# Decode keys of a paged attention step: from matmul transposes of whole pages to VectorE block transposes of quarter pages

## The chip, the core and the metric

The kernel runs on one core of one Trainium2 chip. The metric is the device time of one execution in microseconds. A core has five engines that each work through their own list of instructions and wait for one another by semaphores: TensorE (PE, with the weight load PEld beside it), VectorE (DVE), ScalarE (ACT), GpSimd (POOL) and SyncE (SP), which here does nothing but issue transfers. Sixteen DMA engines move the data.

## What is computed

One layer step for a prompt of 512 tokens and, at the same time, eight decode sequences of eight new tokens each, with 2048 tokens of history per sequence in a paged cache (16 pages of 128 tokens, 8 heads of 64). All is float32. A projection splits each token into the inputs of a gated recurrence (branch A) and of a sparse attention (branch B), in which an indexer picks 256 of the 2056 keys. The part that matters here is the decode side of branch B:

```python
def attend_selected(q, kg, vg, valid):
    logits = jnp.einsum('bthd,btkhd->bhtk', q, kg) * (B_DH ** -0.5)
    logits = jnp.where(valid[:, None], logits, -jnp.inf)
    p = jax.nn.softmax(logits, axis=-1)
    return jnp.einsum('bhtk,btkhd->bthd', p, vg)
# then: o_b * silu(g_b), joined with branch A, times w_out, plus ALPHA * x, layer norm
```

The kernel computes the logits of every cached key and adds a large negative bias to those that the indexer did not pick.

## The kernel before

The decode attention is a loop over `NG` = 32 groups (L831 on TensorE, L1294 on ScalarE, L1611 on VectorE). A group is four pages, 512 tokens, of one of the eight sequences. Its keys and its values are 1 MB each, in `k_buf` and `v_buf`, two buffers each.

- **Loads.** SyncE issues the keys (`page_loads`, L333): per page it reads the page number (`value_load`, L335) and issues one transfer of 256 KB, 128 rows of 2 KB (L336). From the third group on it first waits until the group two before has been turned (L484). GpSimd issues the values in the same way (L1979). ScalarE issues the weights `w_f` of the projections that run inside the loop (L1233).
- **Turning the keys.** A logit needs the head dimension on the partitions, and a page arrives with tokens there. `turn_keys` (L714) makes 16 matmul transposes of 128x128 per group into two PSUM banks; VectorE copies two of the four results out (L1519), ScalarE two (L1270), into `kg`.
- **Logits.** One matmul puts the bias in place (`pick`, L735), then four head pairs multiply 512 tokens, each pair on its own 32 partitions of the output (L738). The queries of a sequence lie in `qbd`, zero outside their own head.
- **Softmax and values.** VectorE takes the maximum of 128x512 (L1526), ScalarE the exponential (L1277), TensorE turns it with four transposes (`turn_probs`, L758), VectorE copies it out (L1539), and 16 small matmuls multiply the values (L769). After a sequence's four groups VectorE weighs them together (`gather_out`, L1560 to L1564).
- **Filling.** Between these steps TensorE runs a piece of the remaining projection per group (`unit`, L814, with L793 and L807). VectorE, besides, strikes the largest scores of the prompt's indexer (`strike`, L1604 and L1606), three instructions per group.

The orders are written out by hand. On TensorE a group `n` is: turn half of its keys, half a unit, turn the probabilities of `n - 1`, turn the other half, half a unit, values of `n - 1`, logits of `n`. After the loop come the prompt's attention and the recurrence (from L935), then the output projection and the norm.

Of the kernel before, what the change touches and what calls it, by code (L numbers as in the profile page):

```python
# [45 lines left out]
def shape_constants():  # L46
# [22 lines left out]
    pick = np.zeros((NS, NSEQ, 4, 32), np.float32)  # L69
    for s in range(NSEQ):  # L70
        for qq in range(NNEW):
            for hh in range(2):
                pick[s * NNEW + qq, s, :, hh * NNEW + qq] = 1
    c["pick"] = pick.reshape(NS, NSEQ * P)
# [12 lines left out]
    c["ofseq"] = (np.arange(NS)[:, None] // NNEW == np.arange(NSEQ)[None, :]).astype(np.float32)  # L87
    return c
# [21 lines left out]
def hybrid_step(nc, x_prompt, x_sample, cache_k, cache_v, cache_kidx, state_hgrn, page_table,  # L110
                w_in, hgrn_lb_logits, hgrn_norm_g, idx_norm_g, idx_norm_b, w_out, ln_g, ln_b,
                c_ident, c_rope, c_tri, c_own, c_pick, c_sameq, c_gather, c_levels, c_seqcols, c_ofseq,
# [7 lines left out]
    with ExitStack() as ctx:  # L120
# [14 lines left out]
        pick = sb("pick", [NS, NSEQ * P], BF16)  # L135
# [41 lines left out]
        pick_f = qiT[0:NS, 0:2].rearrange("p c n -> p (c n)")  # L177
# [48 lines left out]
        tr2, tr2_act, tr2_dve = sem("tr2"), sem("tr2_act"), sem("tr2_dve")  # L226
# [27 lines left out]
        NCONST = 4 * 16  # L254
# [14 lines left out]
        TURNS = [("k", 0), ("k", 1), ("q", NT), ("k", 2), ("k", 3), ("k", NT)] + [("q", t) for t in range(NT)]  # L269
        TURN_NO = {x: n for n, x in enumerate(TURNS)}  # L270
        TURN_AT = {NT: TURNS[0:1], 0: TURNS[1:2], 1: TURNS[2:4], 2: TURNS[4:5], 3: TURNS[5:6]}
# [6 lines left out]
        osb = carve(NSEQ * P).rearrange("p (s n) -> p s n", n=P)  # L278
# [3 lines left out]
        probs = [carve(512) for _ in range(2)]  # L282
        pT = [carve(512) for _ in range(2)]
        probs_n, pT_n, acc = carve(P), carve(P), carve(P)
# [4 lines left out]
        qbd = carve(NSEQ * P)  # L289
        assert at[0] <= SCORES  # L290
        at[0] = SCORES
        v_buf = [carve(4 * W2).rearrange("p (g n) -> p g n", n=W2) for _ in range(2)]
        seq = [small[:, a:a + 32] for a in (0, 160)]
# [3 lines left out]
        qbd_v = qbd.rearrange("p (s j n) -> p s j n", s=NSEQ, j=4)  # L297

        spare = wbuf[:, 1].rearrange("p c n -> p (c n)")
        kg = [spare[:, b * 2048:(b + 1) * 2048].rearrange("p (j n) -> p j n", j=4) for b in range(2)]  # L300
# [5 lines left out]
        kg_tr, kg_dve, kg_act = sem("kg_tr"), sem("kg_dve"), sem("kg_act")  # L306
# [3 lines left out]
        qbd_ok, banks_ok = sem("qbd_ok"), sem("banks_ok")  # L310
        FB, KB0, SB0, PTB, OB, MB = 0, 1, 3, 5, 6, 7

        M_S, M_O, M_P = slice(64, 128), slice(128, 256), slice(256, 384)
# [135 lines left out]
        os_tr, os_ev, ma, ma_ev = sem("os_tr"), sem("os_ev"), sem("ma"), sem("ma_ev")  # L449
# [15 lines left out]
        with nc.Block() as block:  # L465
            @block.sync
            def _(sp):
# [5 lines left out]
                for dst, src in ((sameq, c_sameq), (own, c_own), (pick_f, c_pick), (tri, c_tri)):  # L473
                    sp.dma_start(dst[:], src).then_inc(const_in, 16)
# [16 lines left out]
                sp.wait_ge(o_ok, NSEQ)  # L491
# [7 lines left out]
                for c in range(2):  # L499
                    sp.dma_start(wo[c], wo_rows[:, 4 * c:4 * c + 4]).then_inc(wo_in, 16)  # L500
# [55 lines left out]
            def _(pe):  # L556
# [132 lines left out]
                def turn(x, bank):  # L689
# [4 lines left out]
                    pe.wait_ge(tr2_act, min(n, 6))  # L694
# [19 lines left out]
                def turn_keys(n, half):  # L714

                    if half == 0:
                        pe.wait_ge(k_in[n % 2], 64 * (n // 2) + 64)
                    for j in (2 * half, 2 * half + 1):
                        pe.wait_ge((kg_dve, kg_act)[j % 2], 2 * n + j // 2)
                        for i in range(4):  # L720
                            mm = pe.transpose(psum[:, KB0 + j % 2, i * P:(i + 1) * P],  # L721
                                              k_buf[n % 2][:, i, j * P:(j + 1) * P], ident[:])
                        mm.then_inc(kg_tr, 1)

                def queries(s, j):
                    return qbd[:, s * P + 32 * j:s * P + 32 * j + 32]

                def logits(n):
                    s, g = n // 4, n % 4
                    pe.wait_ge(kg_dve, 2 * n + 2)  # L730
                    pe.wait_ge(kg_act, 2 * n + 2)
                    if n >= 2:
                        pe.wait_ge(ex, q_no(n - 2) + 1)
                    bank = psum[:, SB0 + n % 2, :]
                    pe.matmul(bank, pick[:, s * P:(s + 1) * P], bias_s[:, g * 512:(g + 1) * 512], start=True, stop=False,  # L735
                              skip_group_check=True)
                    for j in range(4):
                        mm = pe.matmul(bank[32 * j:32 * j + 32, :], queries(s, j), kg[n % 2][:, j, :],  # L738
                                       start=False, stop=(j == 3), skip_group_check=True)
                    mm.then_inc(qk, 1)  # L740

                def logits_new(s):
                    bank = psum[:, MB, M_S]
                    if s:
                        pe.wait_ge(o_ok, s)
# [1298 lines left out]
```

## Time and profile before

| | us |
|---|---|
| median of three runs | 763.51 |
| lowest and highest | 761.39 and 763.83 |
| the profiled execution, whole | 759.38 |
| its span, first to last instruction | 757.7 |
| TensorE busy in it | 717.0 (95%) |
| VectorE, ScalarE, GpSimd busy | 464.5, 245.0, 202.2 |
| the decode loop in it | about 261 to 533 |

The page cuts the span in 40 slices of 18.9 us; the decode loop is slices 14 to 28. PE, DVE and so on are shares of time in which the engine works, in tenths; the line DMA is the mean share of the 16 DMA engines. In what follows, a row of the timeline is one or several equal instructions merged, with the start and the length of the merged stretch; a row with "SPq" or "POOLq" is an instruction of an engine's sequencer, not counted as busy. A granted clock of 1.00 is TensorE at 2.4 GHz, of 0.5 at 1.2 GHz.

### The profile page before, as it was taken

The page shows a single profiled execution, that of the slowest core. Times are in us where ns is not written, and L with a number is a line of the kernel's source. Part 1 is how long each engine was busy: PE and PEld are TensorE (multiplying, and loading weights), DVE is VectorE, ACT ScalarE, POOL GpSimd, SP SyncE. Part 2 cuts the span into 40 slices and gives each one's busy share as a digit, 9 for nine tenths or more (in the row PEclk, how much of TensorE's full clock was granted, in tenths as well). Part 3 has the DMA queues.
Part 4 walks back from the last instruction along what each step waited for, and adds up shares of the span by engine and source line. Part 5 has one row for each costly group of instructions (what it writes and reads, how often), then busy time and mean ns, then how long its engine had stood idle before and what let it go on. Part 6 is the DMA issues. An engine that isn't in the chain of part 4 may idle for free.

```text
span 757.7 us, 13976 instructions
## 1 busy us (share of the span) xinstructions
PE 717.0 (95%) x4842; PEld 413.8 (55%) x4842; DVE 464.5 (61%) x976; ACT 245.0 (32%) x559; POOL 202.2 (27%) x329
## 2 busy tenths in 40 slices
PE   4987999999999999999999999999999999879994
PEld 3534444444544555677665556777456677754441
DVE  0204279999999865554556555554747676674435
ACT  3203720114667422222222323222743335430000
POOL 1550005015798722222222222222000002650000
PEclk9989999999999999999999999999999999989998
DMA  9930052042130088898887889886200007400611
GB/s 228 293 109 1 2 204 104 34 146 83 62 113 1 29 266 254 284 351 275 262 277 259 254 255 329 294 270 185 82 1 2 1 2 279 112 15 24 198 42 42
DMA packets 60949, 114.12 MB, mean 151 GB/s; under 512 B 8241, under 2 KB 21634, under 8 KB 60882
## 3 DMA queue, kind: packets, MB, share of 16 engines
q1 hardware_dynamic: 29890, 50.37, 21.1%
q0 software_dynamic: 12512, 40.34, 16.2%
q10 hardware_dynamic: 18480, 22.55, 9.1%
q8 instruction: 39, 0.64, 0.3%
q14 instruction: 28, 0.23, 0.1%
HBM read 106.01 MB, written 7.23 MB: 149 GB/s over the span
## 4 chain that ended last, share of the span: by engine, by line
PE 85%; DVE 3%; DMA 3%; ACT 2%; issue 2%; another core or an unknown queue 2%; ACTq 1%; POOL 1%; SPq 0%; DVEq 0%; POOLq 0%
PE banks L547 16%; PE banks L807 12%; PE banks L793 8%; PE banks L721 7%; PE banks L1072 7%; PE banks L769 4%; PE banks L738 4%; PE banks L895 3%; PE banks L882 3%; PE banks L913 2%; PE banks L685 2%; PE banks L758 2%; PE banks L631 2%; DMA arena<-in_x_prompt 2%
## 5 line engine op out<-in xcount | busy, mean ns | idle before, releaser
L547 PE MATMUL banks<-wbuf,xT 128*128 128x512 f32 (+1 forms) x448 | 150.1, 531 | 3.4 <-issue 3.4
L336 POOL DMA_DIRECT2D arena<-in_cache_v x128 | 68.9, 539 | 198.7 <-issue 198.7
L547 PEld LDWEIGHTS banks<-wbuf,xT 128*128 128x128 f32 (+1 forms) x448 | 66.8, 175 | 80.8 <-issue 74.9
L807 PE MATMUL banks<-wbuf,xT 128*128 128x512 f32 (+1 forms) x288 | 105.0, 530 | 0.0
L1526 DVE TENSOR_REDUCE small<-banks 128x1 f32<-128x512 f32 x32 | 22.1, 691 | 93.0 <-PE banks L738 93.0
L1507 DVE MAX8 small<-arena 64x8 f32<-64x2112 f32 x32 | 75.2, 2348 | 1.3
L1509 DVE MATCH_REPLACE8 arena<-small,arena 64x2112 f32<-64x2112 f32 x32 | 74.7, 2334 | 0.0
L721 PE MATMUL banks<-ident,arena 128*128 128x128 f32 x512 | 68.1, 276 | 0.2 <-DMA arena<-in_cache_k 0.2
L721 PEld LDWEIGHTS banks<-ident,arena 128*128 128x128 f32 x512 | 56.4, 141 | 21.6 <-issue 19.8
L793 PE MATMUL banks<-xT,arena 128*128 128x288 f32 x256 | 67.4, 406 | 0.0
L1270 ACT COPY wbuf<-banks 128x512 f32<-128x512 f32 x64 | 37.2, 582 | 70.0 <-PE banks L721 70.0
L807 PEld LDWEIGHTS banks<-wbuf,xT 128*128 128x128 f32 (+1 forms) x288 | 38.5, 172 | 27.8 <-issue 24.9
L1277 ACT ACTIVATE arena<-banks,small 128x512 f32<-128x512 f32 x32 | 22.0, 688 | 95.8 <-DVE small L1526 95.8
L793 PEld LDWEIGHTS banks<-xT,arena 128*128 128x128 f32 x256 | 46.1, 190 | 10.1
L1947 POOL TENSOR_TENSOR late<-late,arena 128x256 f32<-128x256 f32 (+2 forms) x45 | 46.0, 1023 | 6.0 <-ACT arena L1206 0.9
L1519 DVE COPY wbuf<-banks 128x512 f32<-128x512 f32 x64 | 43.5, 679 | 3.0 <-PE banks L721 3.0
L1913 POOL TENSOR_TENSOR arena<-arena,rope 128x64 f32<-128x64 f32 (+4 forms) x60 | 19.2, 350 | 88.9 <-ACT arena L1130 87.5
L1539 DVE COPY arena<-banks 128x512 f32<-128x512 f32 x32 | 22.1, 690 | 26.4 <-PE banks L758 26.4
L769 PEld LDWEIGHTS banks<-arena 128*16 128x16 f32 x1024 | 25.1, 96 | 17.5 <-issue 16.8
L769 PE MATMUL banks<-arena 128*16 128x128 f32 x1024 | 34.1, 274 | 0.0
L738 PE MATMUL banks<-wbuf,arena 128*32 128x512 f32 x256 | 34.1, 605 | 0.0
L1331 ACT ACTIVATE wbuf<-wbuf,small 128x128 f32<-128x128 f32 (+3 forms) x32 | 18.0, 562 | 40.3 <-DVE small L1718 40.3
(250 smaller groups left out, 1031.0 us busy)
## 6 DMA issues: line engine op xcount, KB each, us to landing
arena<-in_cache_k SPq DMA_DIRECT2D x128, 256.0 KB, 3.4
arena<-in_cache_v POOLq DMA_DIRECT2D x128, 256.0 KB, 3.9
wbuf<-in_w_in ACTq DMA_DIRECT2D x8, 2048.0 KB, 11.3
arena<-in_w_in ACTq DMA_DIRECT2D x8, 512.0 KB, 6.3
arena<-in_x_prompt SPq DMA_DIRECT2D x4, 512.0 KB, 4.7
wbuf<-in_w_out SPq DMA_DIRECT2D x1, 2048.0 KB, 8.0
xT<-in_w_out SPq DMA_DIRECT2D x1, 2048.0 KB, 13.1
out<-wbuf SPq DMA_DIRECT2D x1, 2048.0 KB, 9.4
```

The costliest lines, as they stand in the source:

```text
L336: e.dma_start(buf[n % 2][:, i, :], cache[bass.ds(pg, 1), 0].rearrange("a p h d -> p (a h d)")).then_inc(arrived[n % 2], 16)
L547: mm = pe.matmul(psum[a * NS:a * NS + ROWS[t], n % PB, 0:w // split], xT[:, c, t * P:t * P + ROWS[t]], wbuf[:, WB[g], c, a * w // split:(a ...
L721: mm = pe.transpose(psum[:, KB0 + j % 2, i * P:(i + 1) * P], k_buf[n % 2][:, i, j * P:(j + 1) * P], ident[:])
L738: mm = pe.matmul(bank[32 * j:32 * j + 32, :], queries(s, j), kg[n % 2][:, j, :], start=False, stop=(j == 3), skip_group_check=True)
L769: mm = pe.matmul(psum[32 * j:32 * j + 16, OB, g * P:(g + 1) * P], pT[n % 2][:, i * P + 32 * j:i * P + 32 * j + 16], v_buf[n % 2][:, i, j * ...
L793: mm = pe.matmul(psum[:, FB, 0:HALF], w_f[m % 2][:, c, :], xT[:, c, half * HALF:(half + 1) * HALF], start=(c == 0), stop=(c == KC - 1), sk ...
L807: mm = pe.matmul(psum[a * NS:a * NS + ROWS[t], bank, 0:512 // split], xT[:, c, t * P:t * P + ROWS[t]], wbuf[:, WB[g], c, a * 512 // split: ...
L1072: mm = pe.matmul(psum[:, YB + m % 4, :], mix(c, t), wo[c // 4][:, c % 4, a * 512:(a + 1) * 512], start=(c == 0), stop=(c == KC - 1))
L1507: nc.vector.max(best[0:NS, 0, :], S).then_inc(topk, 1)
L1509: nc.vector.match_replace(S, best[0:NS, 0, :], S, TAKEN).then_inc(topk, 1)
L1519: nc.vector.tensor_copy(kg[n % 2][:, j, :], psum[:, KB0, :]).then_inc(kg_dve, 1)
L1947: nc.gpsimd.tensor_tensor(SP[b], SP[b], src, ALU.add).then_inc(pacc, 1)
```

## The change

The keys are no longer turned by TensorE. VectorE turns them with its transpose, which works on blocks of 32x32 (`turn_keys` on VectorE: two instructions of 128x1024 per group). For that, a page is loaded in four transfers instead of one. Each takes 32 tokens: the partition is the head pair (four) times the token (32), and each partition gets 512 bytes, the two heads of a pair. After the transposes, partition `32 * pair + c` holds element `c` of a 32-element quarter of the pair's 128, for all tokens. So the logits of all four pairs come from one matmul with block-diagonal queries, once for each of the four quarters; the tokens of a group are split in two halves of 256, which lie on the upper and lower 64 partitions of the output. Maximum, exponential and turned probabilities shrink from 128x512 to 128x256; the maximum and the sum of a row must now be joined across the two halves (`across`). The copy of the turned probabilities moves from VectorE to ScalarE.

The new tokens' queries and keys are brought into the same layout by 16 small transfers inside SBUF (`qst`, `kst`) and three more transposes, and TensorE no longer turns them. Outputs are turned back inside the loop, one sequence at a time (`turn_out`, `decoded_out`), which puts the head elements of branch B in another order; gates and the lower half of `w_out` are laid out to match, the latter in four transfers instead of one.

```diff
-        def page_loads(e, cache, buf, arrived, n):
+        def key_pages(e, n):
             for i in range(4):
                 pg = e.value_load(pages[0:1, 4 * n + i:4 * n + i + 1], min_val=0, max_val=NPAGES - 1)
-                e.dma_start(buf[n % 2][:, i, :],
-                            cache[bass.ds(pg, 1), 0].rearrange("a p h d -> p (a h d)")).then_inc(arrived[n % 2], 16)
+                for t in range(4):
+                    e.dma_start(k_buf[n % 2][:, i, t * P:(t + 1) * P],
+                                cache_k[bass.ds(pg, 1), 0].rearrange("z (t c) (a h) d -> t a c (z h d)", t=4, a=4)[t]
+                                ).then_inc(k_in[n % 2], 16)
...
-                for n in range(NG):
-                    if n >= 2:
-                        sp.wait_ge(kg_tr, 4 * (n - 1))
-                    page_loads(sp, cache_k, k_buf, k_in, n)
+                key_pages(sp, 0)
+                key_pages(sp, 1)
+                sp.wait_ge(roped, ROPED_Q[NT])
+                for dst, src in ((qst, q_tok), (kst, k_tok)):
+                    for t in range(2):
+                        for a in range(4):
+                            sp.dma_start(dst[32 * a:32 * a + 32, t * P:(t + 1) * P],
+                                         src[32 * t:32 * t + 32, NT, a * P:(a + 1) * P]).then_inc(new_in, 16)
+                for n in range(2, NG):
+                    sp.wait_ge(kg_ok, 2 * (n - 1))
+                    key_pages(sp, n)
...
                 def logits(n):
                     s, g = n // 4, n % 4
-                    pe.wait_ge(kg_dve, 2 * n + 2)
-                    pe.wait_ge(kg_act, 2 * n + 2)
+                    bank = scores_at(n)
                     if n >= 2:
                         pe.wait_ge(ex, q_no(n - 2) + 1)
+                    for half in range(2):
+                        pe.matmul(bank[NS * half:NS * half + NS], pick[:, s * NS:(s + 1) * NS],
+                                  bias_s[:, g * 512 + 256 * half:g * 512 + 256 * half + 256], start=True, stop=False,
+                                  skip_group_check=True)
+                    pe.wait_ge(kg_ok, 2 * n + 2)
+                    for e in range(2):
+                        for k in range(4):
+                            half, b = k // 2, 2 * (k % 2) + e
+                            mm = pe.matmul(bank[32 * k:32 * k + 32], qbd_v[:, s, b, :],
+                                           kgv[n % 2][:, 8 * half:8 * half + 8, b, :], start=False, stop=(e == 1),
+                                           skip_group_check=True)
                     mm.then_inc(qk, 1)
...
-                def keys_out(n, j):
-                    dve.wait_ge(kg_tr, 4 * n + j + 1)
-                    if j == 0 and n >= 2:
-                        dve.wait_ge(qk, q_no(n - 2) + 1)
-                    nc.vector.tensor_copy(kg[n % 2][:, j, :], psum[:, KB0, :]).then_inc(kg_dve, 1)
+                def turn_keys(n, half):
+                    if half == 0:
+                        dve.wait_ge(k_in[n % 2], 256 * (n // 2) + 256)
+                        if n >= 2:
+                            dve.wait_ge(qk, q_no(n - 2) + 1)
+                    w = slice(1024 * half, 1024 * half + 1024)
+                    nc.vector.transpose(kg[n % 2][:, w], k_buf[n % 2].rearrange("p g n -> p (g n)")[:, w]).then_inc(kg_ok, 1)
...
                     if n and n % 4 == 0:
                         values_new(n // 4 - 1)
+                    if n >= 6 and n % 4 == 2:
+                        turn_out(n // 4 - 1)
```

SyncE's queue in the loop, where it loads one page of a later group. Before, up to the next page:

```order
L335 TENSOR_LOAD pages [waits kg_tr]
L335 ISA x2
L336 ISA
L336 DMA arena<-in_cache_k 128x512
L335 TENSOR_LOAD pages
```

Now, up to the next page (`kg_ok` counts VectorE's transposes, two per group):

```order
L375 TENSOR_LOAD pages [waits kg_ok]
L375 ISA x2
L377 ISA
L377 DMA arena<-in_cache_k 128x1x128
L377 ISA
L377 DMA arena<-in_cache_k 128x1x128
L377 ISA
L377 DMA arena<-in_cache_k 128x1x128
L377 ISA
L377 DMA arena<-in_cache_k 128x1x128
L375 TENSOR_LOAD pages
```

One read of the page number now stands ahead of four transfers, each with an address instruction of its own.

TensorE's queue in one group of the loop, from the logits of the group before. Before:

```order
L738 MATMUL banks<-wbuf,arena 32x512 x4
L721 MATMUL banks<-ident,arena 128x128 x8
L793 MATMUL banks<-xT,arena 128x288 x4
L758 MATMUL banks<-ident,arena 128x128 x4
L721 MATMUL banks<-ident,arena 128x128 x8
L793 MATMUL banks<-xT,arena 128x288 x4
L769 MATMUL banks<-arena 16x128 x16
L735 MATMUL banks<-bias_s,pick 128x512
```

Now:

```order
L780 MATMUL banks<-wbuf,arena 32x256 x8
L849 MATMUL banks<-xT,arena 128x288 x4
L803 MATMUL banks<-ident,arena 128x128 x2
L849 MATMUL banks<-xT,arena 128x288 x4
L817 MATMUL banks<-arena 32x256 x8
L773 MATMUL banks<-bias_s,pick 64x256 x2
```

The sixteen key transposes are gone from it; what follows the logits is the projection piece at once.

VectorE's queue from the maximum of one group to that of the next. Before:

```order
L1526 TENSOR_REDUCE small<-banks 128x1
L1604 MAX small<-late 128x8
L1519 COPY wbuf<-banks 128x512
L1606 MATCH_REPLACE late<-small,late 128x256
L1539 COPY arena<-banks 128x512
```

Now:

```order
L1613 TENSOR_REDUCE small<-banks 128x1
L1693 MAX small<-late 128x8
L1606 STREAM_TRANSPOSE wbuf<-arena 128x1024 x2
L1695 MATCH_REPLACE late<-small,late 128x256
L1695 MATCH_REPLACE late<-small,late 128x384
```

Both transposes of a group stand together, ahead of the strikes and the next maximum; the copies of keys and probabilities are gone.

## Rows read from the trace of the kernel before

**Rows 1.** The page's 40 slices: TensorE and the DMA engines.

```profile
PE   4987999999999999999999999999999999879994
...
DMA  9930052042130088898887889886200007400611
```

**Rows 2.** Busy time by stretch: one group, the loop, a stretch after an idle TensorE.

```profile
344.40:352.93 8.53, 8.53 (x78) 6.09 (x79) 4.04 (x8) 2.24 (x5) 2.15 (x5) 1.00 0.81 249
261.00:530.00 269.00, 268.70 (x2443) 174.02 (x2445) 150.97 (x365) 73.69 (x174) 68.94 (x128) 1.00 0.84 271
...
171.22:179.98 8.76, 8.76 (x18) 3.55 (x18) 8.59 (x11) 2.43 (x7) 4.08 (x8) 0.81 0.51 145
```

**Rows 3.** Timeline of TensorE over one group: start, length, instruction.

```profile
344.33 1.09 PE L721 MATMUL banks<-ident,arena 128*128 128x128 f32 x8
345.26 2.11 PE L793 MATMUL banks<-xT,arena 128*128 128x288 f32 x8
347.20 0.60 PE L758 MATMUL banks<-ident,arena 128*128 128x128 f32 x4
347.64 1.04 PE L721 MATMUL banks<-ident,arena 128*128 128x128 f32 x8
348.51 2.11 PE L793 MATMUL banks<-xT,arena 128*128 128x288 f32 x8
350.55 1.07 PE L769 MATMUL banks<-arena 128*16 128x128 f32 x32
...
351.86 1.06 PE L738 MATMUL banks<-wbuf,arena 128*32 128x512 f32 x8
```

**Rows 4.** Groups by line and shape: VectorE's copies, maximum, and its 128x1024 instructions.

```profile
L1519 DVE COPY wbuf<-banks 128x512 f32<-128x512 f32 x64 | 43.5, 679 | 3.0 <-PE banks L721 3.0
L1526 DVE TENSOR_REDUCE small<-banks 128x1 f32<-128x512 f32 x32 | 22.1, 691 | 93.0 <-PE banks L738 93.0
...
L1876 DVE SCALAR_TENSOR_TENSOR arena<-arena,small 128x1024 f32<-128x1024 f32 x4 | 5.1, 1285 | 0.1
```

**Rows 5.** SyncE's instructions for a key page: duration min/median/max in ns, place.

```profile
L335 SPq TENSOR_LOAD <-pages x128: 263/269/467, 98.5 to 514.3; - x128
L335 SPq FUSED_REGOPS  x128: 152/152/187, 99.0 to 514.6; - x128
L335 SPq SEQ_ASSERT  x128: 18/18/32, 99.2 to 514.8; - x128
...
L336 SPq FUSED_REGOPS  x128: 37/37/48, 99.3 to 514.9; - x128
L336 SPq MOVE arena<-in_cache_k x128: 29/29/38, 99.4 to 515.0; - x128
L336 SPq DMA_DIRECT2D arena<-in_cache_k x128: 332/333/975, 99.4 to 515.0; - x128
...
DMA to landing us min/median/max: 2.5/3.7/9.6
```

**Rows 6.** Timeline of SyncE: the four key issues of one group.

```profile
289.39 3.60 SPq L336 DMA_DIRECT2D arena<-in_cache_k  x4
```

**Rows 7.** SyncE's other issues by line: rows of x, and the load of the state.

```profile
L494 SPq DMA_DIRECT2D arena<-in_x_sample x1: 522/522/522, 727.3 to 727.3; - x1
...
L505 SPq MOVE_SHAPE wbuf<-in_state_hgrn x1: 24/24/24, 642.7 to 642.7; - x1
L505 SPq DMA_DIRECT2D wbuf<-in_state_hgrn x1: 832/832/832, 642.7 to 642.7; - x1
```

**Rows 8.** Packets, MB, share: ScalarE's queue 335-344 us, GpSimd's 320-387 us.

```profile
q10 hardware_dynamic: 1040, 0.52, 19.7%
...
q0 software_dynamic: 2560, 8.39, 35.3%
```

**Rows 9.** Timelines: VectorE before the loop; TensorE at the last group's logits.

```profile
259.01 0.22 DVE L1514 TENSOR_TENSOR bias_s<-arena,own 64x64 bf16<-64x64 f32 x1
...
531.28 1.06 PE L738 MATMUL banks<-wbuf,arena 128*32 128x512 f32 x8
```

More of the change, by code:

```diff
@@ L87, in shape_constants @@
     c["ofseq"] = (np.arange(NS)[:, None] // NNEW == np.arange(NSEQ)[None, :]).astype(np.float32)
+    sel = np.zeros((2, 2, 4, NNEW, 2, 2, 2, NNEW), np.float32)
+    for par in range(2):
+        for a in range(4):
+            for qq in range(NNEW):
+                sel[:, par, a, qq, a // 2, par, a % 2, qq] = 1
+    c["sel"] = sel.reshape(P, NS)
     return c
@@ L498, in _ @@
                 sp.wait_ge(fill, len(FILLS))
-                for c in range(2):
-                    sp.dma_start(wo[c], wo_rows[:, 4 * c:4 * c + 4]).then_inc(wo_in, 16)
+                sp.dma_start(wo[0], wo_rows[:, 0:4]).then_inc(wo_in, 16)
+                for b in range(2):
+                    for l in range(2):
+                        sp.dma_start(wo[1][DH * l:DH * l + DH, 2 * b:2 * b + 2],
+                                     w_out[0, W2:].rearrange("(b l r d) n -> b l d r n", b=2, l=2, r=2)[b, l]
+                                     ).then_inc(wo_in, 16)
                 sp.wait_ge(ke_ok, len(UPDATES))
@@ L756, in turn_probs @@
                         pe.wait_ge(p_ev, q_no(n - 1) + 1)
-                    for i in range(4):
-                        mm = pe.transpose(psum[:, PTB, i * P:(i + 1) * P], probs[n % 2][:, i * P:(i + 1) * P], ident[:])
+                    for u in range(2):
+                        mm = pe.transpose(turned_probs[:, u * P:(u + 1) * P], probs[n % 2][:, u * P:(u + 1) * P], ident[:])
                     mm.then_inc(p_tr, 1)
@@ L764, in values @@
                     pe.wait_ge(v_in[n % 2], 64 * (n // 2) + 64)
-                    if g == 0 and s:
+                    if g == 0 and s >= 2:
+                        pe.wait_ge(o_ok, s - 1)
+                    if g == 2 and s:
                         pe.wait_ge(o_ok, s)
-                    for i in range(4):
-                        for j in range(4):
-                            mm = pe.matmul(psum[32 * j:32 * j + 16, OB, g * P:(g + 1) * P],
-                                           pT[n % 2][:, i * P + 32 * j:i * P + 32 * j + 16],
-                                           v_buf[n % 2][:, i, j * P:(j + 1) * P], start=(i == 0), stop=(i == 3),
+                    for u in range(2):
+                        for k in range(4):
+                            half, par = k // 2, k % 2
+                            mm = pe.matmul(group_out(n)[32 * k:32 * k + 32],
+                                           pT[n % 2][:, u * P + 32 * k:u * P + 32 * k + 32],
+                                           by_parity(v_buf[n % 2][:, 2 * half + u, :])[:, par], start=(u == 0), stop=(u == 1),
                                            skip_group_check=True)
@@ L1001, in _ @@
                 turn_gated(NT)
-                for a in range(2):
-                    pe.wait_ge(turned_ev, 2 * (NT + 1) - 1 + a)
-                    for s in range(4):
-                        mm = pe.transpose(psum[:, a, s * P:(s + 1) * P], osb[:, 4 * a + s, :], ident[:])
-                    mm.then_inc(os_tr, 1)
                 def turn_normed(t):
@@ L1262, in _ @@
                 filled((GB_, 0))
[L1263 to L1270 removed]
+                for t in range(NT):
+                    turned_out(act, nc.scalar.copy, tr2_act, ("q", t), RB + 1 + t)
                 def exponential(n):
@@ L1429, in _ @@
                 me.add(nc.vector.memset(w_seq, 0.0))
+                for a in range(2):
+                    me.add(nc.vector.memset(nmx[a][NS:P, 4:5], -MASKED))
+                    me.add(nc.vector.memset(sums[a][NS:P, 4:5], 0.0))
                 dve.wait_ge(kw_out, 4)
```

317 lines of the change are left out of this document (171 added, 146 removed).

## The prediction, made before the changed kernel ran

> **What bounds the kernel now.** I read the page's slices first. From slice 14 to 28 TensorE is at 9 and the DMA engines mostly at 8 or 9 [rows 1]: two resources are nearly full in the decode loop, one of them a little more so. The table by stretches settles which: TensorE is busy for 268.7 of 269.0 us and the DMA engines for a share of 0.84 [rows 2]. One group is 8.53 us of TensorE without a gap [rows 2], and 32 groups in 269 us make 8.4 us each. In the timeline of one group the two halves of the key transposes take 0.93 and 0.87 us, start to start, the projection piece 1.94 and 2.04, the turned probabilities 0.44, values and bias together 1.31 and the logits about 1.0 [rows 3]. VectorE waits 93.0 us in all for the logits [rows 4], so it has room. SyncE is the engine to look at last, as it is the one that the change loads most. Before, it issues four transfers per group, in 3.60 us of 8.4 [rows 6].
>
> **TensorE: relieved.** The key transposes leave: 0.93 + 0.87 = 1.80 us per group [rows 3]. The turned probabilities halve, 0.44 to 0.22. Logits and values become twice as many matmuls of half the columns (32x256 x8 instead of 32x512 x4) or half as many of twice the columns, and keep their time. That leaves 8.53 - 2.02 = 6.5 us per group.
>
> **VectorE: about even.** It loses three copies of 128x512, the two of keys at 0.679 each, and half of a maximum of 0.691 [rows 4], 2.4 us per group. It gains two transposes of 128x1024 from SBUF to SBUF. No row has a transpose there; the nearest instruction of that width takes 1.285 us [rows 4]. As bounds I take half and twice of it, 0.64 and 2.6. I take 1.2 each, 2.4 in all, as it has one operand less. Even at 2.6 each VectorE needs about 8 us per group, which matters only if the group stays below that.
>
> **SyncE: loaded four times as much.** A page before costs (3.60 - 0.333) / 3 = 1.089 us from issue to issue [rows 6]. Its six instructions add up to 0.838 us [rows 5], so each of the six gaps between them is 0.042. A page now has the same start, and three further transfers, each with its address instruction, its MOVE and its issue: 0.037 + 0.029 + 3 x 0.042 = 0.192 us plus the issue itself. With an issue of d, a group costs 4 x (1.089 - 0.333) + 12 x 0.192 + 16 d = 5.33 + 16 d.
>
> What is d? The bounds are these. At today's 0.333 [rows 5] the group is 10.7 us, more than the 8.4 that it has now. But the transfer changes its form: the read side has three steps (pair, token, 512 bytes) and the two sides differ in shape. Every key issue of before is 128 equal rows on both sides. Another form costs more: 64 rows of x take 0.522 [rows 7], and the load of the state, the only one on SyncE whose sides are cut differently, takes 0.832 and has a shape instruction ahead of it [rows 7]. Hence 10.7, 13.7 or 18.6 us per group. I take 0.832, because that row is the nearest in form. It could be somewhat dear, as that load also cuts each piece read in four; on the other hand I charge nothing for the shape instruction. For the range I keep 0.333 to 1.05.
>
> Two groups are issued long before the loop, as before. From the third on, SyncE waits for the transposes of the group two earlier (kg_ok), which were done while it issued the group between, so it never rests: 30 groups x 18.64 = 559 us. It begins after the first group's transposes, and VectorE is free at 259.2 [rows 9], so at 259.2 + 2.4 = 261.6. The last issue is over at 821. It lands 2.5 us after its start at the earliest [rows 5], 1.7 after its end: 822.6. The transposes of the last group (2.4) and its logits (1.0) end at 826.0. In the trace of before the last logits end at 531.3 + 1.06 = 532.3 [rows 9]. The shift is 293.7 us.
>
> **The rest.** After the last logits ScalarE now copies the turned probabilities, behind a TensorE piece, before it starts the sigmoids: I estimate up to 4 us. Output transposes and two of the four gate instructions go, and the four loads of w_out are issued early: up to 2 us less. I take +2, with 0 to 4. The 16 small transfers stand on SyncE between the key issues of group 1 and those of group 2. They need only the new queries, which are made before the loop, and SyncE has nothing else to do there: no cost, or 16 x 0.5 = 8 us if they came late. That VectorE's and ScalarE's orders change inside the loop costs nothing while a group lasts 18 us: the queue behind the waiting transposes holds strikes, the next maximum and, once in four groups, the weighing, 2 to 4 us in all. If SyncE were not the bound, this cover would be thin.
>
> **Sum.** 757.7 + 293.7 + 2 = 1053.4 us of span, and 1.7 around it as in the profiled run: 1055 us. That run lies 4 us below the median of before, which changes nothing here.
>
> **TensorE's clock.** In the loop it was granted 1.00; after the idle gap ahead of 171.2 us it fell to a mean of 0.81 over the next 8.8 us [rows 2]. With 12 us of idle per group it will fall often. At the lower level, half speed, the 6.5 us become 13, still under 18.6, so this adds only a microsecond or two at the end.
>
> **Rival 1: the keys use fewer DMA engines.** The key transfer's outermost step was 128 rows; on the read side it is now four head pairs. If a transfer is dealt over the engines by that step, four of the sixteen carry all keys. A 512-byte packet takes 0.197 x 9 us x 16 / 1040 = 27.3 ns [rows 8]. A group has 2048 of them, 512 on each of the four: 14.0 us. The values take 0.353 x 67 / 8 = 2.96 us per group on every engine [rows 8], and weights in half of the groups 1024 / 2 / 16 packets, 0.9 us. That is 17.5 us on average, 525 us instead of 559: 1021 us if d is small enough for this to bind, and nothing on top of my sum if it is not. For it speaks only the shape in the diff; no transfer of before has so short an outer step, so no row decides.
>
> The Trainium skill, DMA: Bandwidth & Descriptors, section "Why a DMA increments its semaphore by 16 and not by 1", says that the number of engines is the largest up to 16 that divides the slowest step of both sides. By that rule it would be four here. No row of before shows it, since all of its larger transfers have 64 or 128 rows.
>
> **Rival 2: the issue is cheap.** With d at 0.522 and 16 engines: 30 x 13.7 = 410 us, so 906. With d at 0.333: 320 us, so 815. For it: the key issues of before took 0.333 in the median of 128 [rows 5]. Against it: both other forms [rows 7].
>
> **Rival 3: the issue is dearer than any row.** At 1.05 us (0.832, the shape instruction, and waits for room in the queue, of which the single 0.975 among the key issues is a sign [rows 5]): 22.1 us per group, 1160.
>
> **Rival 4, on the other side: faster.** If SyncE's issues overlapped, so that a transfer cost less than (8.4 - 5.33) / 16 = 0.19 us, the group would fall to what the DMA engines need: 2048 x 27.3 ns / 16 = 3.5 us for keys, 2.96 for values, 0.4 to 0.9 for weights, about 7.2; TensorE would need 6.5. The gain is then 32 x 1.2 to 32 x 1.9, so 700 to 721 us. Against it stands the shortest issue of a key transfer in 128, 0.332 [rows 5], which is over that point.
>
> **Chances.** My forecast, SyncE's issue with d from 0.73 to 0.93, 1005 to 1105 us: 0.42. Rival 1 with a cheaper issue, 1000 to 1045: 0.28. Rival 2, 815 to 1000: 0.18. Rival 3, over 1105: 0.09. Rival 4: 0.03. The range from 890 to 1120 leaves out most of rivals 3 and 4 and the cheap half of rival 2, some 0.18. Faster by over 0.3% (about what a measurement of this kernel can tell from no change): 0.03; within it: 0.01; slower: 0.96.
>
> **What would show it.** Right, if key issues follow each other on SyncE with no wait for kg_ok after the third group, at about 1.02 us apiece, and the waits of VectorE's transposes are for the cache's keys. In rival 1 SyncE's issues would be far shorter than their distance or stretched by a full queue, and the mean share of the DMA engines in the loop would be low although keys are late. VectorE's transpose should be near 1.2 us. TensorE should show idle time ahead of the logits and, in part, a granted clock of 0.5. I am wrong if a group takes less than 13.7 us.

## The result, and the profile after

| | before | after |
|---|---|---|
| median, us (of 4 runs) | 763.67 | 1032.87 |
| lowest and highest | 761.39 and 763.97 | 1025.59 and 1033.87 |
| profiled execution, its span | 759.38, 757.7 | 1032.64, 1030.9 |

The change makes the kernel slower by a factor of 1.3513, 95% interval 1.3446 to 1.358. First the page of after: three of its 40 slices' lines (25.8 us a slice), and the chain that ended last.

```profile
PE   5789999999935446363556373464646899997996
...
PEclk9879999999976768677676676686777899998998
DMA  9600334030444544534443434544443100190221
...
SPq 44%; PE 27%; issue 23%; DVE 3%; DMA 1%; ACT 1%; DVEq 0%; ACTq 0%
SPq L377 33%; SPq L375 11%; PE banks L1129 5%; PE banks L863 3%; PE banks L600 3%; PE banks L953 2%; PE banks L941 2%; PE banks L973 2%; PE banks L684 1%; DMA arena<-in_x_prompt 1%; PE banks L962 1%; PE banks L631 1%; PE banks L674 1%; PE banks L1109 1%; PE banks L1137 1%
```

Where TensorE and the DMA engines were both near 9 [rows 1], both now stand near 4 to 5, for 20 slices instead of 15. Two resources at half load and a longer loop mean that something outside them sets the pace; the chain names it: 44% of the span is SyncE's sequencer, all of it at two lines, the issue of a key transfer (L377) and the read of the page number (L375). Next, SyncE's instructions by line, duration in ns as min/median/max, the same view as [rows 5].

```profile
L377 SPq FUSED_REGOPS  x512: 37/37/48, 105.7 to 797.0; - x171
L377 SPq MOVE arena<-in_cache_k x512: 29/38/42, 105.8 to 797.1; - x171
L377 SPq DMA_DIRECT2D arena<-in_cache_k x512: 537/554/4596, 105.9 to 797.2; - x171
...
  DVE wbuf L1606: 343.6, 30
...
L375 SPq TENSOR_LOAD <-pages x128: 437/772/869, 104.9 to 793.6; - x128
L375 SPq FUSED_REGOPS  x128: 157/165/185, 105.4 to 794.4; - x128
L375 SPq SEQ_ASSERT  x128: 18/18/37, 105.6 to 794.7; - x128
```

The issue went from 0.333 to 0.554 us and is made four times as often. The register read in front of it went from 0.269 to 0.772, although it is the same instruction on the same data. A page is 0.772 + 0.165 + 0.018 + 4 x (0.037 + 0.038 + 0.554) plus 15 gaps of 0.042, 4.1 us, and a group 16.4. The maximum of 4.596 shows a third thing: 45 of the 512 issues take more than 0.7 us, together 36.0 us above the median, 1.2 per group. From the third group to the last issue, 268.26 to 797.73 us, a group takes 529.5 / 30 = 17.65 us.

The timeline of a group (start, length, in brackets the idle time before it), then two stretches in the view of [rows 2], and the queues between 400 and 500 us:

```profile
410.64 20.41 SPq L377 DMA_DIRECT2D arena<-in_cache_k  x20
...
417.83 2.37 DVE L1606 STREAM_TRANSPOSE wbuf<-arena 128x1024 f32<-128x1024 f32 x2 [11.23 <-DMA arena<-in_cache_k]
420.26 1.93 PE L780 MATMUL banks<-wbuf,arena 128*32 128x256 f32 x16 [8.66 <-DVE wbuf L1606]
422.12 2.96 PE L849 MATMUL banks<-xT,arena 128*128 128x288 f32 x8
```

```profile
300.00:760.00 460.00, 237.81 (x1435) 119.81 (x1434) 137.32 (x314) 42.26 (x144) 55.96 (x104) 0.71 0.45 136
413.55:431.11 17.56, 8.77 (x56) 5.27 (x56) 6.58 (x14) 1.34 (x4) 2.64 (x5) 0.69 0.52 148
```

```profile
q1 hardware_dynamic: 12182, 6.05, 20.3%
q0 software_dynamic: 1807, 5.91, 18.9%
```

SyncE's row has no pause in it; VectorE waits 11.23 us for the keys, TensorE 8.66 us for VectorE. TensorE's work of a group is 8.77 us at a mean granted clock of 0.69: the logits after the idle stretch take 1.93 us instead of about 1.0. Last, the key queue q1. Its 6.05 MB are 11,816 packets of 512 bytes, and it counts 12,182. The 366 more are packets of 4 bytes, and 6.05 MB are 92.3 transfers: four such end packets per transfer.

### The profile page after: what moved, and what is told of

Same layout as the page of the kernel before. It is cut to its first block, busy times and chain, and to the rows that moved or that the text cites. A ratio compares the mean times of both kernels' runs of the same rounds, so it can differ in the third digit from the quotient of the medians.

```text
span 1030.9 us, 13429 instructions
## 1 busy us (share of the span) xinstructions
PE 729.9 (71%) x4026; PEld 381.0 (37%) x4026; DVE 481.8 (47%) x986; ACT 220.7 (21%) x551; POOL 202.6 (20%) x330
## 4 chain that ended last, share of the span: by engine, by line
SPq 44%; PE 27%; issue 23%; DVE 3%; DMA 1%; ACT 1%; DVEq 0%; ACTq 0%
SPq L377 33%; SPq L375 11%; PE banks L1129 5%; PE banks L863 3%; PE banks L600 3%; PE banks L953 2%; PE banks L941 2%; PE banks L973 2%; PE banks L684 1%; DMA arena<-in_x_prompt 1%; PE banks L962 1%; PE banks L631 1%; PE banks L674 1%; PE banks L1109 1%; PE banks L1137 1%
## 5 line engine op out<-in xcount | busy, mean ns | idle before, releaser
L780 PE MATMUL banks<-wbuf,arena 128*32 128x256 f32 x512 | 59.7, 613 | 258.7 <-DVE wbuf L1606 258.7
L1606 DVE STREAM_TRANSPOSE wbuf<-arena 128x1024 f32<-128x1024 f32 x64 | 75.9, 1224 | 343.6 <-DMA arena<-in_cache_k 343.6
L600 PE MATMUL banks<-wbuf,xT 128*128 128x512 f32 (+1 forms) x448 | 151.8, 538 | 4.8 <-issue 4.8
L863 PE MATMUL banks<-wbuf,xT 128*128 128x512 f32 (+1 forms) x288 | 123.9, 614 | 0.0
L849 PE MATMUL banks<-xT,arena 128*128 128x288 f32 x256 | 86.2, 489 | 0.0
L817 PE MATMUL banks<-arena 128*32 128x256 f32 x512 | 34.3, 385 | 0.0
L1129 PE MATMUL banks<-wbuf,late 128*128 128x512 f32 x64 | 29.0, 595 | 0.9 <-DVE wbuf L1892 0.9
L1129 PE MATMUL banks<-xT,late 128*128 128x512 f32 x64 | 28.8, 592 | 0.0
L1263 ACT ACTIVATE arena<-arena 128x256 f32<-128x256 f32 (+2 forms) x48 | 28.6, 620 | 0.0
L953 PE MATMUL banks<-late 64*128 64x128 f32 (+3 forms) x64 | 25.7, 482 | 0.0
L1695 DVE MATCH_REPLACE8 late<-small,late 128x256 f32<-128x256 f32 (+2 forms) x48 | 25.7, 540 | 0.0
```

Source lines behind the costliest of these rows:

```text
L600: mm = pe.matmul(psum[a * NS:a * NS + ROWS[t], n % PB, 0:w // split], xT[:, c, t * P:t * P + ROWS[t]], wbuf[:, WB[g], c, a * w // split:(a ...
L780: mm = pe.matmul(bank[32 * k:32 * k + 32], qbd_v[:, s, b, :], kgv[n % 2][:, 8 * half:8 * half + 8, b, :], start=False, stop=(e == 1), skip ...
L849: mm = pe.matmul(psum[:, FB, 0:HALF], w_f[m % 2][:, c, :], xT[:, c, half * HALF:(half + 1) * HALF], start=(c == 0), stop=(c == KC - 1), sk ...
L863: mm = pe.matmul(psum[a * NS:a * NS + ROWS[t], bank, 0:512 // split], xT[:, c, t * P:t * P + ROWS[t]], wbuf[:, WB[g], c, a * 512 // split: ...
L953: pe.matmul(psum[:, 3 + a % 2, 0:(b + 1) * P], qT[r:r + DH, h // 2, b * P:(b + 1) * P], kT[r:r + DH, h // 2, 0:(b + 1) * P], start=True, s ...
L1129: mm = pe.matmul(psum[:, YB + m % 4, :], mix(c, t), wo[c // 4][:, c % 4, a * 512:(a + 1) * 512], start=(c == 0), stop=(c == KC - 1))
```

## The experiments

Two explanations compete for the 17.65 us. **Issue:** SyncE's own instructions, 16.4 us. **Four engines** (rival 1): a key transfer uses four of the sixteen DMA engines, and these carry 14 us of key packets besides a share of the values. The four end packets say that the second is true of the layout; whether it sets the time is the question.

### Half of the issuing moved to ScalarE

From the third group on ScalarE issues two of a group's four pages, at the end of its turn of the loop; the transfers are those of after.

```diff
+                    if 1 <= n < NG - 1:
+                        act.wait_ge(kg_ok, 2 * n)
+                        key_pages(act, n + 1, (2, 3))
-                    key_pages(sp, n)
+                    key_pages(sp, n, (0, 1))
```

> The changed kernel, but from the third group on ScalarE issues the key transfers of the last two pages of each group and SyncE those of the first two. The transfers themselves are the same. Theory A (SyncE's issue alone is the bound, the data side has room): SyncE's share falls from 16.5 to about 8.3 us per group, so the group falls from 17.7 to about 9 and the time to some 770 to 790 us. Theory B (the keys use four of the sixteen DMA engines, which need about 17.4 us per group for keys, values and weights): nothing to gain from a second issuer; 1015 to 1035 us, and key issues stretched by a full queue on both engines.

992.03 us, a ratio to before of 1.3016 (1.2966 to 1.3066).

```profile
L377 SPq DMA_DIRECT2D arena<-in_cache_k x272: 537/612/3081, 103.0 to 742.9; - x136
L377 ACTq DMA_DIRECT2D arena<-in_cache_k x240: 539/1033/4554, 272.2 to 753.9; - x120
...
SPq L375 <- DVE wbuf L1610: 183.7, 29, 34.3
```

SyncE now rests 183.7 us (34.3 of them ahead of the third group, where it rested 32.8 in after too), so its instructions bind no more; and yet only 41 of 269 us come back. The issues on ScalarE have a median of 1.033 us against a minimum of 0.539: something holds them up, most likely a full queue. The group is 16.3 us (its first and last key issue on ScalarE lie 29 groups and about a half apart). The packet records of this trace say that four engines are full: between 300 and 740 us fewer than four packets are in flight in 2.5% of the time, and exactly four in 34%, more often than any other number. So I read 16.3 as the price of the four engines, a hair under SyncE's 16.4: two limits at nearly the same height, each enough for most of the loss. Not shown apart is what ScalarE's own place in the loop adds: it issues in one lump, and its exponentials stand behind that.

### The same pieces over sixteen and over eight engines

The outermost step of the transfer decides over how many engines it goes, so two kernels change that alone, to 16 (shown) and to 8 (x=8). Both bring the keys in another order, with wrong tokens in the places, so that the decode output is not the reference's; sizes and counts stay.

```diff
-  cache_k[bass.ds(pg, 1), 0].rearrange("z (t c) (a h) d -> t a c (z h d)", t=4, a=4)[t]
+  cache_k[bass.ds(pg, 1), 0].rearrange("z (y x) (a h) d -> a x y (z h d)", x=16, a=4)[t]
```

> The changed kernel with the same 512 key transfers of 128 pieces of 512 bytes, but each reads 16 x 8 tokens of one head pair, so that the outermost step of the read is 16 and not 4. The keys come in another order and the decode outputs are wrong; nothing else differs. Theory A (issue bound, cost does not depend on the outer step): 16.5 us per group without the stalls by a full queue, about 995 to 1000 us. Theory B (four engines): the engine bound goes from 17.4 to about 7.4 us; what is left is SyncE's issue, between 13.7 us per group (read of the page number back at 0.27 us, issue 0.52 to 0.55; about 915 us) and 16.5 (998 us).

> As the run with 16 x 8 tokens, but 8 x 16, so the outermost step is 8. Decode outputs are wrong. If the number of engines follows the outermost step, each key transfer leaves 8 completion packets and the eight engines need 7.0 + 3.0 + 0.9 = 10.9 us per group, below SyncE's issue: no stalls, the same time as the step of 16 if the issue cost is the same for both (915 to 1000 us), near 998 if any number below 16 makes the next read of the page number slow. If the step does not matter: 1033 us as the changed kernel.

Sixteen: 925.2 us (1.2139, 1.2089 to 1.2189), a group of 14.2 us. Eight: 1033.94 us (1.3566, 1.3512 to 1.362), a group of 17.9. The lines of sixteen, then of eight, with the key queue between 400 and 500 us:

```profile
L377 SPq DMA_DIRECT2D arena<-in_cache_k x512: 538/538/1387, 102.8 to 690.1; - x171
L375 SPq TENSOR_LOAD <-pages x128: 262/268/470, 101.8 to 687.3; - x128
...
q1 hardware_dynamic: 16219, 7.39, 25.9%
```

```profile
L377 SPq DMA_DIRECT2D arena<-in_cache_k x512: 604/620/1581, 101.7 to 799.2; - x171
L375 SPq TENSOR_LOAD <-pages x128: 437/778/945, 100.7 to 795.5; - x128
...
q1 hardware_dynamic: 12202, 5.88, 19.9%
```

By the arithmetic above, the end packets are 16 per transfer in the first (16,219 less 7.39 MB / 512, over 112.8 transfers) and 8 in the second. The number of end packets follows the outermost step: 4, 8, 16. That it is the number of engines is the rule cited in rival 1, and the traces agree with it in all three.

With eight engines each carries half of what four had to, hardly an issue is stretched (8 of 512, 3.4 us in all), and the time is still that of after. That the two times are equal is chance. The issue is dearer, 0.620 against 0.554, which the expectation did not have (it put a slow read at 998 us), so that SyncE's own instructions are 17.5 us per group here against 16.4 in after. What it shows is that a group can last 17.9 us with the data side out of the way: the issue side alone is enough, here for all of the loss, and at after's 16.4 for most of it. And it isn't a matter of the instructions written: with sixteen engines the same register read takes 0.268 us, with eight or four 0.77.

### Why the register read is slow

In the eight-engine kernel the four reads of a group are put together, ahead of its sixteen transfers (its output has the same tokens out of place).

```diff
-            for i in range(4):
-                pg = e.value_load(pages[0:1, 4 * n + i:4 * n + i + 1], min_val=0, max_val=NPAGES - 1)
+            pgs = [e.value_load(pages[0:1, 4 * n + i:4 * n + i + 1], min_val=0, max_val=NPAGES - 1) for i in range(4)]
+            for i, pg in enumerate(pgs):
```

> e3_outer8 with one thing changed: the four page numbers of a group are read one after another, ahead of its 16 key transfers, instead of one ahead of each four. In e3_outer8 a group took 17.9 us on SyncE, hardly any issue was stretched, and the register read stood at 0.778 us in the median against 0.268 with sixteen engines. Theory A: the sequencer is still busy with the transfer that it issued last (one that doesn't use all sixteen engines), and the next instruction that reads memory waits for that. Then only the first of the four reads is slow, the other three take 0.27, and a group falls by 3 x 0.51 = 1.5 us to 16.4; over 30 groups 46 us, so about 988 us. Theory B: every read is slow as long as such transfers are under way. Then all four stay near 0.78, a group stays at 17.9 and the time at 1034.

979.58 us (1.2849, 1.277 to 1.2928), a group of 16.0 us.

```profile
L374 SPq TENSOR_LOAD <-pages x128: 261/266/966, 99.7 to 727.1; - x128
```

The median falls from 0.778 to 0.266: only the first read of a group, the one right behind a transfer, is still slow (0.787 us in the group at 341 us, the next three 0.262, 0.263 and 0.266; in the whole run none of these takes over 0.289). Of the 1.9 us by which a group shrinks, the reads are 1.5. Theory A holds: the cost belongs to the transfer that stands before the read, and one that uses all sixteen engines doesn't have it. The Trainium skill, DMA: Bandwidth & Descriptors, section "Why a DMA increments its semaphore by 16 and not by 1", says that a queue of this kind with k engines under 16 has the issuing sequencer write the missing 16 - k counts itself. That would be work which the sequencer has left over after such a transfer. The runs show the delay and that it comes with fewer than sixteen engines, not the write itself.

### One head pair per transfer

Cutting a page by head pair instead of by token brings the same keys to the same places in as many transfers and packets. Both sides then step through 32 tokens, four quarters, 512 bytes: equal shapes and an outermost step of 32.

```diff
-                for t in range(4):
-                    e.dma_start(k_buf[n % 2][:, i, t * P:(t + 1) * P],
-                                cache_k[bass.ds(pg, 1), 0].rearrange("z (t c) (a h) d -> t a c (z h d)", t=4, a=4)[t]
+                for a in range(4):
+                    e.dma_start(k_buf[n % 2][32 * a:32 * a + 32, i, :].rearrange("c (t n) -> c t n", t=4),
+                                cache_k[bass.ds(pg, 1), 0].rearrange("z (t c) (a h) d -> a c t (z h d)", t=4, a=4)[a]
```

> The changed kernel with the keys cut the other way: each of the 16 transfers of a group brings one head pair of one page, 32 partitions with four pieces of 512 bytes, outermost step 32 on both sides, equal shapes. The result in SBUF is the same. Theory B plus a cheap issue for equal shapes: SyncE needs 5.33 + 16 x 0.333 = 10.7 us per group, 7.0 less than 17.7, over 30 groups 210 us: about 823 us, with SyncE still the bound. If the issue stays at 0.55 and the read at 0.77: 16.5 us, about 998. If only the issue stays at 0.55: 14.1 us, about 925.

830.42 us (1.0883, 1.0834 to 1.0933), a group of 10.96 us.

```profile
L377 SPq DMA_DIRECT2D arena<-in_cache_k x512: 316/317/1830, 104.8 to 594.3; - x171
L375 SPq TENSOR_LOAD <-pages x128: 263/268/467, 103.8 to 591.9; - x128
...
q1 hardware_dynamic: 21604, 9.84, 40.7%
```

The issue is at 0.317 us, under the 0.333 of before. The sixteen-engine kernel paid 0.538 for transfers of the same size and the same number of pieces, with sides written in different shapes. That the difference in shape makes the price fits these two, but a later run speaks against it as the whole rule. 202 of the 269 us lost were the way in which a page was cut. SyncE still never rests in the loop: sixteen issues at 0.317 and the rest of its list are 10.4 us, while TensorE would need about 6.5 at full clock.

### The pair cut, with two issuers

The first kernel adds the edit of the first experiment to the pair cut. The second issues page 2 earlier on ScalarE, ahead of its copy of the projection piece, and page 3 behind it:

```diff
+                    if 1 <= n < NG - 1:
+                        act.wait_ge(kg_ok, 2 * n)
+                        key_pages(act, n + 1, (2,))
                     if n < NG:
                         kind, i, h = UNITS[n]
...
                     if 1 <= n < NG - 1:
-                        act.wait_ge(kg_ok, 2 * n)
-                        key_pages(act, n + 1, (2, 3))
+                        key_pages(act, n + 1, (3,))
```

> The kernel that loads by head pair, with the last two pages of each group (from the third) issued by ScalarE, after it has copied the projection piece. If SyncE's issue is the only thing between that kernel (830 us) and the gain for which VectorE's transposes make room, the group falls from 10.9 us to what the DMA engines or TensorE need, 6.5 to 7.5 us, so 715 to 745 us, faster than before. If ScalarE's 5.3 us of issue per group delay the exponential on which TensorE waits, 8 to 9.5 us per group, 750 to 790 us.

> As the run with two issuers, but ScalarE issues one page after the turned probabilities and the other after the projection piece. If ScalarE's long block of issues matters, this one is faster by up to 1 us per group, 30 us; if the DMA engines are the bound, the two are equal.

With both pages together: 827.8 us (1.0918, 1.0844 to 1.0992), no gain to speak of, although SyncE waits 191.3 us for VectorE in it. Both theories fail there. Spread: 803.63 us (1.0591, 1.0517 to 1.0666), a group of 10.2 us. SyncE waits 170.0 us in all for VectorE, so it binds no longer, and the kernel still stands 5.9% above before. The stretch from 300 to 500 us in the view of [rows 2], first of before, then of the spread kernel:

```profile
300.00:500.00 200.00, 199.77 (x1861) 130.00 (x1854) 110.89 (x272) 55.65 (x134) 50.05 (x93) 1.00 0.87 282
```

```profile
300.00:500.00 200.00, 155.43 (x1071) 78.92 (x1069) 104.05 (x239) 31.36 (x107) 43.05 (x80) 0.86 0.93 233
```

The DMA engines are busier, 0.93 against 0.87, and move less, 233 GB/s against 282. Their packets became slower: averaged over this stretch the 512-byte ones take 34 ns on SyncE's queue and 36 on ScalarE's (27.2 on SyncE's in after), the values' 4096-byte ones 235 (188 before). The values' part of this is not the pair cut's alone: they already took 210 in after, 209 with sixteen engines and 217 with eight. Two runs ask whether the slower traffic matters and where it is from.

### Small pieces alone, in the kernel before

The kernel before with the rows of a page landing in four pieces of 512 bytes, 2 KB apart, still one transfer per page:

```diff
+                    e.dma_start(buf[n % 2].rearrange("p h (g d) -> p g h d", g=4)[:, i],
+                                cache[bass.ds(pg, 1), 0].rearrange("a p (h b) d -> p h (a b d)", h=4)
+                                ).then_inc(arrived[n % 2], 16)
...
-                                              k_buf[n % 2][:, i, j * P:(j + 1) * P], ident[:])
+                                              k_buf[n % 2][:, j, i * P:(i + 1) * P], ident[:])
```

> The kernel before, with one thing changed: a key page still comes in one transfer of 128 rows, but each row lands as four pieces of 512 bytes at a stride of 2 KB (the buffer is ordered pair, page), and the transposes read it there. TensorE and the number of issues stay as they are. Theory A: four packets of 512 bytes cost 4 x 27 ns to 4 x 33 ns against 105 ns for one of 2048, so the DMA share in the decode loop stays between 0.84 and 0.92 and the time within 1% of before, 757 to 771 us. What e4_by_pair to e6_pair_two_spread lose against before then doesn't come from the size of the pieces but from where they lie and when they are issued. Theory B: small pieces alone hold the kernel back at this load, as the DMA engines' share of 0.93 in e6 suggests; then the group grows past 8.4 us and the time to 780 or more. The issue itself should tell by the way whether more, equal steps on both sides make it dearer than 0.333 us.

773.34 us (1.0107, 1.0038 to 1.0176), four executions from 765.02 to 778.82, the last one profiled. Slower by about 1%, at the edge of what theory A allowed and below B's 780. Small pieces as such are not the main part of the pair cut's 5.9%: key packets take 28.7 ns here and the values' 178.

```profile
L337 SPq DMA_DIRECT2D arena<-in_cache_k x128: 542/543/1929, 104.7 to 535.6; - x128
```

The issue costs 0.543 us here, against 0.333 with whole rows, and not the pair cut's 0.317, although in both kernels the two sides are written with equal steps. So equal shapes are not enough for the cheap price. Two things differ from the pair cut: a transfer has 512 pieces instead of 128, and the four pieces of a row lie apart in the buffer and back to back in the page, where in the pair cut it is the other way round. Which of them costs the 0.2 us was not tried.

### The pair cut with fewer value bytes

```diff
+                r = P if n < 2 else 32
-                e.dma_start(v_buf[n % 2][:, i, :],
-                            cache_v[bass.ds(pg, 1), 0].rearrange("a p h d -> p (a h d)")).then_inc(v_in[n % 2], 16)
+                e.dma_start(v_buf[n % 2][0:r, i, :],
+                            cache_v[bass.ds(pg, 1), 0].rearrange("a p h d -> p (a h d)")[0:r]).then_inc(v_in[n % 2], 16)
```

> e6_pair_two_spread with one thing changed: from the third group on each value transfer brings 32 of the page's 128 rows (64 KB instead of 256 KB), so values of the other rows are stale and the decode output is not the reference's. All instructions, issues and waits stay. In e6 the DMA engines stand at a share of 0.93 between 300 and 500 us while they move 233 GB/s; before the change it was 0.85 at 280 GB/s. Theory A: the engines are the bound of e6, because the keys' packets of 512 bytes take 34 to 35 ns there (27 to 29 elsewhere) and those of the values 236 (187 before). With three quarters of the value bytes gone a group is no longer held by them: it falls from 8.9 us towards the 7 to 7.5 that TensorE and VectorE need with a partly halved clock, 30 x 1.4 to 30 x 1.9, so 745 to 765 us. Theory B: the bound is issue and latency (two sequencers, ScalarE issuing between its own instructions); these don't change, and the time stays within 10 us of 804.

775.86 us (1.0189, 1.0118 to 1.026), 28 of the 40 us by which the spread kernel lies above before. The group falls from 10.2 us, not from the 8.9 of the expectation, to 9.2. The DMA share falls too:

```profile
300.00:500.00 200.00, 158.87 (x1158) 82.73 (x1157) 112.61 (x256) 33.67 (x115) 42.70 (x87) 0.91 0.70 177
```

It lands between the theories: the load on the DMA engines is the larger part of what the pair cut with two issuers lacks. For the smaller part latency, ScalarE's issues in the chain and the clock (0.91) are left, and no run separates them. The length of a value packet doesn't follow the load: at a share of 0.70 they take 258 ns, more than the 235 at 0.93. Even with three quarters of the value bytes gone the new way isn't below 763 us.

### The kernel before, again

> The kernel before once more, for a second trace of it. In the changed kernel SyncE's first key load started at 104.9 us and in the other runs at 100.7 to 103.8, against 98.5 in the one trace of before. If that part of the delay is the change's, this run shows 98 to 99 again; if it varies from run to run, some other value.

763.09 us. Its first key load starts at 101.7 us, against 98.5 in the trace shown ahead of the prediction and 104.9 in after. So this start varies by 3.2 us in the same kernel, and between 99.7 (the reads put together) and 104.9 in the changed ones. Nothing shows that the change itself delays it.

## Why the prediction was right or wrong

The time was 1032.87 us: inside the range, 22 us under the forecast. The steps that led there did worse than the sum: over 30 groups the issue was taken 133 us too long, and the slower register read and the stretched issues, for which the sum had nothing, put 96 back. That so little of it is left is luck.

- **SyncE sets the pace: right.** It starts each page behind the last without a pause, and the eight-engine kernel shows that such a list, there 17.5 us, is enough without any limit on the data side. The sizes in it were off, as the next three points tell.
- **The issue, d = 0.832: mis-sized.** The median is 0.554. The load of the state was taken because it seemed nearest in form; in price the load of x_sample, 0.522, came nearer [rows 7]. This alone would have made a group 16 x 0.278 = 4.4 us shorter than 18.64.
- **The register read carried over at 0.269: wrong, and not seen as a term at all.** "A page now has the same start" was the step that failed. The read takes 0.772 behind a transfer on four engines, 2.0 us per group.
- **No waits for room in the queue in the forecast itself: wrong by 1.2 us per group.** Rival 3 had them in its price. With 0.2 for slightly longer register instructions the terms give 18.64 - 4.4 + 2.0 + 1.2 + 0.2 = 17.6, against 17.65 measured.
- **Rival 1: true as a mechanism and not a rival.** Four engines carry the keys; with SyncE's list halved the group is 16.3 us, not 17.5. The prediction let either the one or the other decide, "nothing on top of my sum". With 16.4 and 16.3 both matter: some issues are stretched, and SyncE, which never rests, can't make that good. Bursts of values on the four engines are the likely cause, not a shown one. Its 1021 us came closest to the result, by a sum that isn't quite what happened.
- **Rivals 2 to 4.** The cheap issue exists, with equal shapes: 830.42 us where d = 0.333 was said to give 815, and 925.2 where d = 0.522 was said to give 906. Both forecasts are low by 15 to 19 us. Rival 3 (22.1 us a group) and rival 4 (below 8.4) did not occur; no version, with two issuers or with fewer bytes, got under the time of before. "Equal sides are cheap" held for the pair cut and failed for the pieces in the kernel before (0.543).
- **Start of the third group: 261.6 foretold, 268.26 measured.** VectorE was free for the first transposes at 265.9 us, 6.7 later than the 259.2 of before, as the whole program ran late from the first key loads on, which began 6.4 us later. In the repeat of before VectorE was free at 262.7, so 3.5 us at least are variation between executions.
- **Turning on VectorE: right.** Two transposes take 2.37 us, 1.2 each.
- **The end of the loop: 1.8 us too short.** From the last issue to the end of the last logits 5.1 us were forecast; it took 6.9 (797.73 to 804.61): the landing 2.5 after the issue's end instead of 1.7, and the logits 1.94 at the lower clock instead of 1.0. **The rest:** the span grew by 273.2 us and the last logits moved by 804.6 - 532.3 = 272.3, so 0.9 is left where 2 was taken.
- **TensorE relieved, its clock hidden: right.** 8.77 us of work at 0.69 fits into 17.56, with 8.66 us of waiting ahead of the logits.

Sum of the misses against the forecast span of 1053.4: +6.7 for the start, 30 x 17.65 - 559.2 = -29.7 for the groups, +1.8 and -1.1 for the end, 1031.1. The span was 1030.9.

## What to carry to other kernels

Before cutting a transfer in pieces, add up the issuing engine's list per piece and compare it with the loop it must hide under; here sixteen issues in a loop of 8.4 us could not fit at any of the prices seen. If it must be cut, cut so that the outermost step is a multiple of sixteen, and read the issue's own price for each way to cut: the same bytes, pieces and places cost 830 us one way and 1033 the other. And where the DMA engines already stand at 0.84, ask what the new pieces do to the other traffic before moving work off a full TensorE.

## What the runs showed of the hardware

- A register read right behind a transfer on four or eight DMA engines took 0.77 to 0.79 us, and 0.27 behind one on sixteen or behind another read.
- An issue on SyncE of 128 pieces of 512 bytes took 0.317 us with equal sides, and with unequal ones 0.538 over sixteen engines, 0.620 over eight and 0.554 over four. One of 512 such pieces, back to back in the page and apart in the buffer, took 0.543, one of 128 whole rows 0.333.
- Moving half of SyncE's issues to a second sequencer gave 41 us where the data side stood just below it, nothing when ScalarE issued in one lump, and 27 us when it issued in two.
- With keys cut by pair and two issuers 512-byte packets took 34 to 36 ns, against 27.2 in after and 28.7 with the same size of piece in the kernel before. The values' 4096-byte packets took 235 ns, against 188 before; with keys cut by token, over four, eight or sixteen engines, they took 209 to 220. Whether the reason is the stride on the cache's side or the more mixed order of packets wasn't tried.
